# Moving v's and x's transfers to ScalarE's queue, with a third u buffer, other start-up order and shorter left products in pooling

## The diff under test

- `shuffle_v` goes: v of a group is written to a DRAM buffer by one transfer and read back in the channel layout by another (`v_out`, `v_in`), both issued by ScalarE between its activations.
- Loads and stores of x in the first layer of a later tile, and all stores but the last tile's, are issued by ScalarE as well.
- u has three buffers, in the order `U_BUF`; the waits name the transfer that last read the buffer (`u_old`).
- The parameters are loaded ahead of x; at the start the sums of squares of chunk 2 come after a and b of chunk 1, and some others a place or two later.
- The left product in pooling covers 16 columns in place of 128.
- GpSimd issues the loads of Z and O of g = 0 and 2 in another order between the builds of the taps.

```diff
+U_BUF = (0, 1, 2, 0, 1, 0, 1, 0)
+U_OLD = (7, 6, 2, 0, 1, 3, 4, 5)
+def u_old(n, e):
+    old = U_OLD[e]
+    return 8 * (n - (old >= e)) + old + 1
...
+    vd = nc.dram_tensor("vd", [8, 8, 128, S], BF16, kind="Internal").ap()
...
+        u_sb.append(rbreg[:, 1024:1024 + 4 * US].bitcast(BF16).rearrange("r (p s) -> r p s", p=P))
...
         def pool(g, c, e):
...
-                    left = b > 0 or t > 0
+                    left = (b > 0 or t > 0) and a < 16
...
-                        mm = q.matmul(out=o, lhsT=lt[:, e * 128:e * 128 + 128], rhs=PM[:, 4 + e // 2, a:],
-                                      start=False, stop=True)
+                        mm = q.matmul(out=o[:, 0:16 - a], lhsT=lt[:, e * 128:e * 128 + 128],
+                                      rhs=PM[:, 4 + e // 2, a:16], start=False, stop=True)
...
-                            if g == 0 and c == 0:
-                                rms(0, 0, 1 + e)
+                            if g == 0 and (c, e) in ((0, 0), (1, 0)):
+                                rms(0, 0, 1 + c)
...
             def history_in(g, e):
...
+                m = u_old(n, e)
+                if m > 0:
+                    q.wait_ge(d_uph[(m - 1) % 2], 128 * ((m - 1) // 2 + 1))
+                    q.wait_ge(a_ho, m)
+                q.activation(out=u_sb[U_BUF[e]][:, :, 0:HC], in_=hist[j][:, e, :, :], func=AF.Copy).then_inc(a_hi, 1)
...
+            def v_out(g, e):
+                n, w, a = conv_no(g), e % 2, zs(g)
+                q.wait_ge(v_ph, 4 * (8 * n + e) + 4)
+                q.dma_start(out=vd[e].rearrange("g r s -> r g s")[:, :, a:],
+                            in_=vph[w][:, :, a:]).then_inc(d_vw[w], 16)
+            def v_in(g, e):
+                n, w, a = conv_no(g), e % 2, zs(g)
+                q.wait_ge(d_vw[w], 16 * (4 * n + e // 2 + 1))
...
+                q.dma_start(out=v_ch[:, e, :, a:],
+                            in_=vd[e].rearrange("g (c p) s -> (g c) p s", p=P)[:, :, a:]).then_inc(d_v[e], 16)
...
                             tanh_b(g, e, c)
+                            if c == 1:
+                                if e >= 3:
+                                    v_in(g, e - 3)
+                                if L == 0 and t:
+                                    store_x(q, t - 1, (e - 2) // 2, e % 2)
                         square_v(g, e - 2)
+                        v_out(g, e - 2)
...
                             silu_z(g, c, e)
                             if c == 0 and e == 0:
                                 square_v(g, 6)
+                                v_out(g, 6)
+                                v_in(g, 5)
...
                             if c == 0 and e == 3:
                                 ln_root(g)
+                                v_in(g, 6)
+                                v_in(g, 7)
+                            i = 8 * c + e - 12
+                            if L == 0 and t and i >= 0 and i % 2 == 0:
+                                load_x(q, t, i // 4, i // 2 % 2)
...
-            load_x(0, 0, 0)
-            load_x(0, 0, 1)
             q.dma_start(out=prm[:], in_=prm_d[:]).then_inc(d_prm, 16)
-            for c in range(1, 3):
+            for c in range(3):
                 for i in range(2):
-                    load_x(0, c, i)
+                    load_x(q, 0, c, i)
...
                         shuffle_u(g, e)
-                        shuffle_v(g, e - 2)
```

More of the change, by code:

```diff
@@ L289, in build_program @@
         d_uph = [sem(f"d_uph{i}") for i in range(2)]
+        d_vw = [sem(f"d_vw{i}") for i in range(2)]
         d_v = [sem(f"d_v{i}") for i in range(8)]
@@ L332, in bank, with load_x, store_x @@
             return ps[PLACE[(kind,) + key] % 4]
+        def load_x(q, t, c, i):
+            if t:
+                q.wait_ge(d_o[c], 32 * t)
+            a = SKIP_AB[0] if t == 0 and c == 0 else 0
+            src = x_d[:, t, XOFF[c]:XOFF[c] + 8 * N[c]].rearrange("r (k n) -> r k n", k=NQ)
+            q.dma_start(out=x_sb[c][:, 4 * i:4 * i + 4, a:],
+                        in_=src[:, 4 * i:4 * i + 4, a:]).then_inc(d_x[c][i], 16)
+        def store_x(q, t, c, i):
+            q.wait_ge(v_fin, 24 * t + 8 * c + 4 * i + 4)
+            a = HALO if t == 0 and c == 0 else 0
+            dst = out_d[:, t, XOFF[c]:XOFF[c] + 8 * N[c]].rearrange("r (k n) -> r k n", k=NQ)
+            q.dma_start(out=dst[:, 4 * i:4 * i + 4, a:],
+                        in_=x_sb[c][:, 4 * i:4 * i + 4, a:]).then_inc(d_o[c], 16)
         def tensor_program(q):
@@ L501, in tensor_program @@
                             proj_ab(g, e, c)
-                            if g == 0 and c == 0:
-                                rms(0, 0, 1 + e)
-                            elif L == 0 and c == 0 and e == 1:
+                            if g == 0 and (c, e) in ((0, 0), (1, 0)):
+                                rms(0, 0, 1 + c)
+                            elif L == 0 and t and c == 0 and e == 1:
                                 rms(t - 1, 4, 2)
@@ L545, in tensor_program @@
                         proj_o(g, c, e)
-                        if L == 3 and t + 1 < NT and (c, e) == (0, 3):
+                        if L == 3 and t + 1 < NT and (c, e) == (0, 5):
                             rms(t + 1, 0, 2)
-                        if c and e == (3 if L == 3 and t + 1 < NT else 1):
+                        if c and e == (3 if L == 3 and t + 1 < NT else 2 if c == 1 and is_conv(g) else 1):
                             rms(t, L + 1, c - 1)
@@ L591, in history_in @@
             def history_in(g, e):
-                n, w, j = conv_no(g), e % 2, layer(g)[2]
+                n, j = conv_no(g), layer(g)[2]
                 if layer(g)[1] == 0 and g and e == 0:
                     q.wait_ge(v_hn, hn_no(g, 0) + 8)
[L595 to L598, removed]
+                if layer(g)[1] == 0 and g and e == 2:
+                    q.wait_ge(v_hn, hn_no(g, 2) + 8)
+                if n and e == 2:
+                    q.wait_ge(v_n2, 12 * n)
+                m = u_old(n, e)
[3 more added lines that the diff above has]
+                q.activation(out=u_sb[U_BUF[e]][:, :, 0:HC], in_=hist[j][:, e, :, :], func=AF.Copy).then_inc(a_hi, 1)
             def history_out(g, e):
-                w, j = e % 2, layer(g)[2]
+                j = layer(g)[2]
                 q.wait_ge(v_u, EVICT[("a", g, e, 2)])
-                q.activation(out=hist[j][:, e, :, :], in_=u_sb[w][:, :, S:S + HC], func=AF.Copy).then_inc(a_ho, 1)
+                q.activation(out=hist[j][:, e, :, :], in_=u_sb[U_BUF[e]][:, :, S:S + HC], func=AF.Copy).then_inc(a_ho, 1)
             def silu_z(g, c, e):
@@ L621, in square_v @@
                 q.activation(out=sqph[:, :, a:], in_=vph[e % 2][:, :, a:], func=AF.Square).then_inc(a_vsq, 1)
+            def v_out(g, e):
[6 more added lines that the diff above has]
+                q.wait_ge(d_vw[w], 16 * (4 * n + e // 2 + 1))
+                if e == 0 and g:
+                    t, L, j = layer(g)
+                    q.wait_ge(m_pool, 24 * n)
+                    if L == 0:
+                        q.wait_ge(d_prev[1], 16 * t)
+                    else:
+                        q.wait_ge(d_prev[0], 16 * (t + 1))
+                q.dma_start(out=v_ch[:, e, :, a:],
+                            in_=vd[e].rearrange("g (c p) s -> (g c) p s", p=P)[:, :, a:]).then_inc(d_v[e], 16)
             def ln_root(g):
@@ L660, in scalar_program @@
                     history_in(g, 1)
+                    if g == 0:
+                        root(0, 0, 1)
                     for c in range(3):
@@ L663, in scalar_program @@
                             tanh_b(g, e, c)
[L664 to L669, removed]
+                            if g == 0 and (c, e) == (0, 0):
+                                for k in range(NQ):
+                                    square_x(0, 0, 2, k)
+                            elif g == 0 and (c, e) == (0, 1):
+                                root(0, 0, 2)
+                            elif L == 0 and t and c == 0 and e == 1:
                                 root(t - 1, 4, 2)
@@ L689, in scalar_program @@
                                 square_v(g, 6)
+                                v_out(g, 6)
+                                v_in(g, 5)
                             if c == 0 and e == 1:
                                 square_v(g, 7)
+                                v_out(g, 7)
                             if c == 0 and e == 3:
                                 ln_root(g)
+                                v_in(g, 6)
[3 more added lines that the diff above has]
+                                load_x(q, t, i // 4, i // 2 % 2)
                             if 8 * c + e >= 11:
@@ L767, in make_u @@
             def make_u(g, e, c):
-                n, w, m = EVICT[("b", g, e, c)], e % 2, 8 * conv_no(g) + e
+                n, m = EVICT[("b", g, e, c)], u_old(conv_no(g), e)
                 width = wab(g, c)
-                if c == 0 and m >= 2:
-                    q.wait_ge(d_uph[w], 128 * (m // 2))
```

(45 more changed lines are left out.)

## What the kernel has to compute

```python
for i in range(4):                       # x: (2, 16384, 1024) float32
    hn = rmsnorm(h, norm_g[i]); j = i // 2
    if i % 2 == 0:                       # convolution layer
        a, b, z = split(hn @ w_in, 3)    # 1024 columns each
        u = a * sigmoid(b)
        v = causal_depthwise_conv(u, 31 taps) + dw_b
        y = silu(layernorm(v)) * silu(z)
    else:                                # pooling layer
        u, z = split(hn @ w_in, 2)
        d = mean of the last w tokens of u, minus u    # w = 2, 4, 8, 16 by group of 256 columns
        y = (d @ w_grp + b_grp) * scale * silu(z)
    h = h + y @ w_out
return rmsnorm(h, final_g)
```

## The kernel as it stood

| | |
|---|---|
| time, median of 3 | 2089.19 us (2088.24 to 2102.55) |
| the profiled execution: its time, its span | 2101.95 us, 2100.3 us |
| busy: PE, PEld, DVE, ACT, POOL | 1949.3, 1101.0, 899.2, 818.8, 642.8 us |
| the chain that ended last: PE, SPq, DVE, issue, DMA, ACT | 69%, 11%, 8%, 5%, 3%, 3% |
| of it, SPq at L1085 (transfers of u), at L1100 (of v) | 6%, 4% |
| TensorE's idle time ahead of L371 (a and b), L390 (convolution), L359 (sums of squares) | 36.6, 40.3, 50.1 us |
| transfers of u and v: count, KB each | 384 of 45.0 KB, 256 of 44.0 KB shown |
| parameters asked for, time to landing | 2.11 us, 13.94 us |

### Profiler output for the unedited kernel

The page is one execution under the profiler, slowest core; times in us unless marked ns, Lnnn a source line. Parts: engine busy times, 40 slices in busy tenths (PEclk is TensorE's granted clock), DMA queues, the critical chain, the costliest instruction groups (busy, mean ns, idle before and its releaser), DMA issues.

```text
span 2100.3 us, 35194 instructions; the slowest of 8 cores (2066.4 to 2100.3 us)
## 1 busy us (share of the span) xinstructions
PE 1949.3 (93%) x12025; PEld 1101.0 (52%) x12176; DVE 899.2 (43%) x1413; ACT 818.8 (39%) x1379; POOL 642.8 (31%) x466
## 2 busy tenths in 40 slices
PE   4989999897999998899999999999899999999997
PEld 1655455465445555544546644545554454664453
DVE  3324724442742732381352283264238135228335
ACT  4124533312645421453332363542245333236333
POOL 3671040265011077214017401106811401740100
PEclk9999999998999999999999999999999999999998
DMA  9584322557542258532245453325953224541312
GB/s 216 115 149 91 74 46 41 89 115 133 172 77 48 61 92 212 157 70 46 46 74 101 76 187 61 51 41 110 227 162 64 45 41 79 99 98 43 61 26 111
DMA packets 182267, 199.79 MB, mean 95 GB/s; under 512 B 118864, under 2 KB 131280, under 8 KB 178768
## 3 DMA queue, kind: packets, MB, share of 16 engines
q0 software_dynamic: 48336, 93.77, 26.5%
q1 hardware_dynamic: 133760, 103.76, 18.5%
HBM read 221.37 MB, written 21.04 MB: 115 GB/s over the span
## 4 chain that ended last, share of the span: by engine, by line
PE 69%; SPq 11%; DVE 8%; issue 5%; DMA 3%; ACT 3%; DVEq 0%; ACTq 0%
PE ps L432 20%; PE ps L489 14%; PE ps L371 13%; PE ps L446 10%; SPq L1085 6%; PE ps L390 4%; SPq L1100 4%; PE ps L359 3%; DVE slot L749 3%; DMA creg<-creg 2%; PE ps L469 1%; DVE x L851 1%; PE ps L473 1%; ACT sq L566 1%; PE ps L407 1%
## 5 line engine op out<-in xcount | busy, mean ns | idle before, releaser
L371 PE MATMUL ps<-slot,wr 128*128 128x512 bf16 (+3 forms) x2258 | 472.4, 366 | 36.6 <-DVE creg L774 30.5
L954 POOL TENSOR_TENSOR cw<-band,prm_sb 128x2560 bf16<-128x2560 f32 x96 | 451.1, 4724 | 159.8 <-DVE x L758 63.5
L432 PE MATMUL ps<-slot,wr 128*128 128x512 bf16 (+4 forms) x2258 | 468.2, 357 | 2.4
L945 POOL DMA_DIRECT2D wr<-w x308 | 165.6, 548 | 933.9 <-PE ps L489 412.6
L371 PEld LDWEIGHTS ps<-slot,wr 128*128 128x128 bf16 x2304 | 226.8, 99 | 260.5 <-issue 55.9
L432 PEld LDWEIGHTS ps<-slot,wr 128*128 128x128 bf16 x2304 | 219.3, 98 | 191.2 <-issue 0.4
L774 DVE SCALAR_TENSOR_TENSOR creg<-tmp,ps 128x512 bf16<-128x512 f32 (+2 forms) x144 | 91.0, 636 | 411.4 <-ACT tmp L588 399.2
L838 DVE SCALAR_TENSOR_TENSOR slot<-ps,bs,slot 128x512 bf16<-128x512 f32 (+2 forms) x144 | 99.9, 694 | 368.3 <-ACT slot L614 335.9
L614 ACT ACTIVATE slot<-ps 128x512 bf16<-128x512 f32 (+4 forms) x288 | 157.1, 550 | 243.7 <-PE ps L432 241.5
L489 PE MATMUL ps<-vreg,wr 128*128 128x512 bf16 (+3 forms) x1152 | 228.5, 358 | 6.0 <-DVE x L851 3.4
L566 ACT ACTIVATE sq<-x 128x512 bf16<-128x512 f32 (+3 forms) x312 | 170.0, 581 | 164.0 <-DVE x L853 82.1
(11 more groups left out here) (58 smaller groups left out, 1494.9 us busy)
## 6 DMA issues: line engine op xcount, KB each, us to landing
wr<-w POOLq DMA_DIRECT2D x308, 256.0 KB, 5.7
creg<-creg SPq DMA_DIRECT2D x384, 45.0 KB, 2.6
wr<-wps POOLq DMA_DIRECT2D x48, 256.0 KB, 3.3
vreg<-creg SPq DMA_DIRECT2D x256, 44.0 KB, 2.7
x<-x SPq DMA_DIRECT2D x10, 1024.0 KB, 9.3
out<-x SPq DMA_DIRECT2D x10, 1024.0 KB, 4.0
band<-band SPq DMA_DIRECT2D x48, 160.0 KB, 5.6
rb<-lnd SPq DMA_DIRECT2D x12, 512.0 KB, 5.9
```

Of the source, the lines that this page charges most:

```text
L371: mm = q.matmul(out=o[:, 0:wab(g, c)], lhsT=wr[:, w, k * 128:k * 128 + 128], rhs=hn(g, c)[:, k, lo(g, c):], start=(k == 0), stop=(k == NQ ...
L432: mm = q.matmul(out=o[:, 0:wzo(g, c)], lhsT=wr[:, w, k * 128:k * 128 + 128], rhs=hn(g, c)[:, k, zo(g, c):], start=(k == 0), stop=(k == NQ ...
L945: q.dma_start(out=wr[:, n % NS, :], in_=piece).then_inc(d_w[n % NS], 16)
L954: q.tensor_tensor(out=cw[2 * (e % 2) + h].rearrange("r g (c i) -> r g c i", i=P), in0=half_band.rearrange("r (g i) -> r g i", i=P).unsquee ...
```

## On the chip

Run time went down by 1.1%.

| | before | after |
|---|---|---|
| time, median of 21 runs each (lowest to highest) | 2096.12 us (2088.24 to 2318.1) | 2083.96 us (2062.82 to 2315.49) |
| ratio after to before, 95% interval | | 0.9894 (0.9874 to 0.9914) |
| profiled execution: time, span | 2101.95, 2100.3 us | 2080.66, 2079.0 us |

The account below looks back on a forecast made before the run. The prediction took TensorE to bound the kernel, busy in 1949.3 of 2100.3 us. Gains of 57 (gaps), 16 (clock), 15 (left products) and 4 (start) sum to 92 us, about 86 kept: 2003 us, range 1960 to 2050.

Parts of the forecast that it names:

- two thirds of the gaps, 57 us: TensorE's gaps in six convolution stretches and z behind g = 0 and g = 2, about 86 us: 57 us would come back.
- half of the clock's loss, 16: Convolution stretches: a granted clock of 0.94 to 0.97 costs about 33 us against full speed; 16 us would come back.
- 33 us of clock loss: Convolution stretches: what the clock of 0.94 to 0.97 was taken to cost against full speed, about 33 us.
- the 73 us: The 57 us expected from TensorE's gaps and the 16 us expected from the clock, taken together.
- a few us for ScalarE's waits at its own queue: ScalarE's queue: ScalarE now waits there, so of the 92 us summed about 86 were kept.
- the strongest way to a slower kernel: ScalarE blocks on v's writes, tanh holds TensorE: 4 us for each of 48 groups, 190 us, about 2190; chance 0.04.
- 4 us for parameters ahead of x: Start of the kernel: with parameters loaded ahead of x, the squares start some 4 us sooner.
- 15 us for the left products: Pooling: 512 left products at 0.06 us shrink to an eighth of the columns; half of their 29 us is saved, 15.
- the term of gaps and clock: Convolution stretches and z behind g = 0 and g = 2: 57 us from gaps plus 16 us from the clock.

## Review

### Why the forecast had the direction right and the size wrong

The forecast was 2003 us, 86 us faster than the 2089.19 known then. The measured ratio of 0.9894 (0.9874 to 0.9914) is a gain of 22 us, outside the range of 1960 to 2050. Below, g counts the layers; the even ones, 0 to 10, are convolutions, and x is stored and loaded in those of g = 4 and g = 8. A stage runs from the first product of a and b to the last convolution of the layer; its length is the median of the eight cores.

**The main cause.** ScalarE now issues the read of v, and before each it waits in its program until the write of v to DRAM has landed. Where the DMA engines are full that takes up to 20.3 us against a median of 4.3, and the tanh and SiLU behind the wait hold TensorE. Issuing the same reads one channel group later, with all transfers kept and landing as late as ever (18.9 us at worst), brought the ratio from 0.9894 to 0.976 (0.9725 to 0.9795), 28 us, and cut ScalarE's wait for these writes on core 4 from 46.7 to 0.5 us. The Trainium skill, DMA: Bandwidth & Descriptors, section "Rules for kernel authors", says the same as advice: issue a transfer early and wait on its semaphore late; this run agrees, with 28 us. That x stands ahead of the write on ScalarE's queue is not what makes it late: with x's transfers put back on SyncE's queue the ratio stayed at 0.9895. While the late write of g = 4 was under way the DMA engines' busy share on core 4 was 1.10; in g = 6, at a share of 0.71, no transfer of v on that core took over 4.8 us. The Trainium skill, same page, section "Issuing engines are not separate DMA queues", says that transfers issued by ScalarE, SyncE and GpSimd run on the same 16 DMA engines, and this pair of runs agrees.

**Term: two thirds of the gaps, 57 us, and half of the clock's loss, 16.** This is the step that failed. It took the gaps as waits on SyncE's queue, which the change empties. In g = 6 and g = 10, where x doesn't move, the stages did fall, from 121.9 and 122.1 to 114.7 and 113.3 us, and the clock in g = 6 came back to 1.00. Even there v's transfers were the smaller part: with them back on SyncE's queue and all else as changed the two stages took 117.3 and 117.2 us, so 4.6 and 4.9 of the 7.2 and 8.8 us came without moving v. The third u buffer is the likely source; it was not run alone. In g = 4 and g = 8 the gap changed its owner, and the stages fell by only 3.3 and 1.1 us; with the reads later they fell to 115.2 and 115.9, 14.5 and 11.9 under before. Behind g = 0 and g = 2 the time from the last convolution to the end of the next pooling layer, with z in it, grew by 7.1 and 3.1 us, pooling's gain included, since SiLU waited too; with the reads later they were 0.0 over and 0.4 under before. In the convolution stages of g = 2 to g = 10 the changed kernel won 31.9 us against the profile of before, and 22.1 against that of the kernel with the short left products alone, whose convolutions are those of before. With g = 0 and the z's behind g = 0 and g = 2 counted in, as the forecast did, these eight stretches take 1180.1 us in the kernel with the left products alone and 1181.0 in the changed kernel: of the 73 us nothing was left. With the reads late and the start's old order they take 1142.6, a gain of 37.5. So even then only half of the term came. (Its 33 us of clock loss also counts idle time at the lowered clock; over TensorE's busy time alone it is about 30.)

**Term: a few us for ScalarE's waits at its own queue.** The mechanism was named, and even put up as the strongest way to a slower kernel, but it was charged at 6 of 92 us in the sum and at 190 on the other side. It measured 28.

**Term: 4 us for parameters ahead of x.** The first product of a came 3.0 us sooner (26.5 to 23.5), near the forecast. What the forecast left unread was the new order behind it. Two normalizations stand ahead of the first u, and VectorE gets through them only when GpSimd's first build of the taps ends; TensorE waited 7.0 us for that u on core 0, was granted a clock of 0.73 from 20 to 50 us where it had 0.94 before, and the stage of g = 0 grew from 144.6 to 151.9. With the old order and the parameters still first it was 140.4, and with the late reads as well 144.6 in place of 150.5. So this part cost 6 to 11 us and took the 3 us back with it.

**Term: 15 us for the left products.** The size was right. Alone on the kernel before they gave a ratio of 0.9929 (0.9893 to 0.9965), 15 us; a pair of products went from 112 to 78 ns. By these ratios it was two thirds of what the whole change won. Whether the 22 ns that a left product still takes are those of its weight load, as the forecast had it, no run shows.

**Moving v, by itself, won nothing.** With v put back into eight transfers on SyncE's queue, and all else as changed, the ratio was 0.9908 (0.988 to 0.9937), within the intervals of 0.9894. Its round trip through DRAM pays only with the reads late.

**What is left.** With the reads late and the start's old order the kernel took 2031.98 us, ratio 0.9709 (0.9681 to 0.9737), a gain of 61 us where 86 were forecast. The 25 us that are missing lie in the term of gaps and clock, which gave 37.5 for 73 where 6 had been set aside. A part of that was a sample: the gaps had been counted on core 4, the slowest, in an execution of 2101.95 us, where the stage of g = 4 was 136 us against a median of 129.7 over the cores and of 124.4 in the profile of the kernel with the left products alone. How the rest divides was not tried, and neither the third u buffer nor the new order of GpSimd's loads was run alone.

### What to carry to other kernels

When transfers move to a compute engine's queue, price the wait ahead of each issue and not the issue: whatever the engine has to do next stands behind the slowest landing, here 20 us where the median is 4, so give a dependent read a full step of slack and look at the landing times in the stretch where the DMA engines are full. Before a gap in TensorE's time that is put down to a queue is counted as won, compare a stage with and without the extra traffic, and count it in more than one profile: the same convolution code took 129.7 us in one and 124.4 in another. An order at the start is to be read on every engine that it touches; one step moved ahead of the operation that frees a bank cost 6 to 11 us here, where the earlier data gave 3.

### What the runs showed of the hardware

- VectorE's normalization (both tensors in SBUF) stood still while GpSimd's build ran: on core 0 two took 7.73 us (six more behind the build 4.05) and the second ended 0.5 us after the build, while VectorE's product of u, with one of its tensors in PSUM, ran in 0.65 us during the build in the kernel before. The Trainium skill, SBUF — State Buffer, section "SBUF: two separate sides", has a port pair shared by the two engines that one holds for its whole instruction, against VectorE operations with two SBUF inputs; the traces agree.
- Landing times depended on the stretch more than on size. In the medians of the changed kernel 45 KB transfers took 3.1 us and 352 KB writes 4.3, while one such write took 19.6 us where the DMA share was 1.10, and the 45 KB transfers took 11.8 in a window of share 1.06 (765 to 795 us, with x's transfers back on SyncE's queue).
- A product of 16 columns behind one of 128, each with its own load of 128 columns of weights, added 22 ns (78 less 56), its load included.
